# Two of the modulation steps moved to later places in TensorE's order

## The edit

The layer 1 product 0 is made at head 3 instead of head 0, and so its transposition at head 4 instead of head 1, on TensorE and on VectorE, which both read `MOD_AT`. On TensorE alone, the transposition of layer 0's row 5 is issued after the transpositions of `qn`, `ckv` and `kr` and ahead of the gate rows, instead of at the last gate tile. VectorE's own order for row 5 stays as it was.

```diff
-MOD_AT = {0: 0, 5: 1, 10: 2, 12: 3}
+MOD_AT = {3: 0, 5: 1, 10: 2, 12: 3}
...
                 if n == 13:
                     mod_product(0, 5, 7)
-                if n == 15:
-                    mod_turned(0, 5, 7)
             unit_turned(14)
...
             last.then_inc(*S.up("krT_mm"))
+            mod_turned(0, 5, 7)
             gate_rows(0)
             unit_turned(15)
```

## What the kernel has to compute

```python
cond = jax.nn.silu(c); cond_ctx = jax.nn.silu(c_ctx)
for i in range(DEPTH):                       # DEPTH = 2, D_MODEL = 1024
    sh, sc, gt = jnp.split(cond @ w_mod[i] + b_mod[i], 3, axis=-1)
    sh_c, sc_c, gt_c = jnp.split(cond_ctx @ w_mod[i] + b_mod[i], 3, axis=-1)
    h_lat = x * (1.0 + sc[:, None]) + sh[:, None]
    h_ctx = ctx * (1.0 + sc_c) + sh_c
    y_lat, y_ctx = mixer_i(h_lat, h_ctx, ...)  # i = 0: latent attention, i = 1: S5
    x = _layernorm(DEEPNORM_ALPHA * x + gt[:, None] * y_lat, ln_g[i], ln_b[i])
    ctx = _layernorm(DEEPNORM_ALPHA * ctx + gt_c * y_ctx, ln_g[i], ln_b[i])

def _mla_mixer(...):
    q_dn, kv_dn, k_rope, gate = jnp.split(h @ w_in, MLA_SPLITS, axis=-1)
    ckv = _rmsnorm(kv_dn, kv_norm)
    q = (_rmsnorm(q_dn, q_norm) @ w_uq).reshape(b, n, 16, 128 + 64)
    # scores of q (projected by w_uk, and rotated) with ckv and k_rope, softmax,
    # times ckv, then w_uv, times silu(gate), then w_out
```

## Baseline

| | before |
|---|---|
| median of 3 runs | 1564.42 us (1564.18 to 1565.56) |
| the profiled execution's own time | 1564.42 us |
| its span in the profile | 1562.5 us |
| TensorE matmul busy | 1499.3 us (96%) |
| VectorE busy | 872.9 us (56%) |
| ScalarE busy | 402.4 us (26%) |
| GpSimd busy | 565.9 us (36%) |
| chain that ended last | TensorE 90%, DMA 4%, VectorE 3%, ScalarE 1%, issue 1% |

### Its profile

How to read it: one execution, slowest core, us unless ns; L and a number is a source line. 1 busy time by engine, 2 the same in 40 slices (tenths; PEclk the granted TensorE clock), 3 DMA queues, 4 the chain that set the end, 5 groups by cost and what they waited for, 6 DMA issues and landing times.

```text
span 1562.5 us, 25477 instructions
## 1 busy us (share of the span) xinstructions
PE 1499.3 (96%) x10192; PEld 1127.4 (72%) x10192; DVE 872.9 (56%) x1745; ACT 402.4 (26%) x956; POOL 565.9 (36%) x412
## 2 busy tenths in 40 slices
PE   4999999999999999999998999999999999999998
PEld 3455556666655568898877888886788874688887
DVE  5879955454578978378576222253533332265642
ACT  1222243333312122332233011000223550232210
POOL 5013340000003303101103977783486201477774
PEclk9999999999999999999999999999999999999999
DMA  9856780130486636838585555554544123455441
GB/s 332 217 182 194 244 269 16 46 116 14 158 259 204 224 136 181 309 136 323 211 304 210 185 175 175 170 183 160 198 162 161 56 108 108 141 178 163 165 148 68
DMA packets 172605, 272.99 MB, mean 175 GB/s; under 512 B 51405, under 2 KB 85304, under 8 KB 171208
## 3 DMA queue, kind: packets, MB, share of 16 engines
q1 hardware_dynamic: 146096, 201.08, 38.1%
q0 software_dynamic: 16512, 42.49, 8.5%
q10 hardware_dynamic: 9880, 27.78, 4.9%
HBM read 228.26 MB, written 42.99 MB: 174 GB/s over the span
## 4 chain that ended last, share of the span: by engine, by line
PE 90%; DMA 4%; DVE 3%; ACT 1%; issue 1%; POOL 0%; SPq 0%; DVEq 0%; ACTq 0%; POOLq 0%
PE bank L499 84%; PE bank L502 6%; DMA memory<-in_w_mod 1%; DMA memory<-mc_scratch 1%; DMA memory<-in_mla_w_in 1%; DMA memory<-in_mla_w_uv 1%; DVE memory L2418 0%; DVE memory L2425 0%; DVE memory L2422 0%; DVE memory L2419 0%; DVE memory L2575 0%; ACT memory L1515 0%; ACT memory L1739 0%; DVE memory L2570 0%; ACT memory L1591 0%
## 5 line engine op out<-in xcount | busy, mean ns | idle before, releaser
L499 PE MATMUL bank<-memory 128*128 128x256 f32 (+8 forms) x9244 | 1402.3, 354 | 38.3 <-DMA memory<-in_w_mod 8.2
L499 PEld LDWEIGHTS bank<-memory 128*128 128x128 f32 (+4 forms) x9244 | 1021.8, 165 | 373.9 <-issue 246.1
L2784 POOL DMA_DIRECT2D mc_scratch<-memory x32 | 28.0, 876 | 498.9 <-DVE memory L2139 441.1
L502 PEld LDWEIGHTS bank<-memory 128*128 128x128 f32 (+1 forms) x948 | 107.9, 141 | 56.9 <-issue 33.6
L502 PE MATMUL bank<-memory 128*128 128x128 f32 (+1 forms) x948 | 124.3, 275 | 21.0 <-ACT memory L1359 9.0
L2823 POOL TENSOR_TENSOR memory<-memory 128x1024 f32<-128x1024 f32 (+1 forms) x34 | 80.9, 2380 | 143.0 <-PE bank L499 95.8
L2809 POOL DMA_DIRECT2D memory<-mc_scratch x32 | 17.3, 543 | 189.3 <-PE bank L499 189.3
L2825 POOL TENSOR_TENSOR memory<-memory 128x1024 f32<-128x1024 f32 (+1 forms) x34 | 81.0, 2382 | 2.7
L2790 POOL DMA_DIRECT2D k_scratch<-memory x128 | 76.5, 630 | 12.7 <-ACT memory L1432 12.3
L2828 POOL TENSOR_TENSOR memory<-memory 128x1024 f32<-128x1024 f32 (+1 forms) x34 | 80.0, 2353 | 2.7
L2826 POOL TENSOR_TENSOR memory<-memory 128x1024 f32<-128x1024 f32 (+1 forms) x34 | 80.5, 2368 | 0.0
(11 more groups left out here) (305 smaller groups left out, 1286.2 us busy)
## 6 DMA issues: line engine op xcount, KB each, us to landing
memory<-in_s_w_glu SPq DMA_DIRECT2D x32, 1024.0 KB, 7.6
memory<-in_w_mod SPq DMA_DIRECT2D x12, 2048.0 KB, 14.1
memory<-in_w_ffn_up SPq DMA_DIRECT2D x22, 1024.0 KB, 7.0
memory<-in_w_in SPq DMA_DIRECT2D x10, 2048.0 KB, 8.0
mc_scratch<-memory POOLq DMA_DIRECT2D x32, 512.0 KB, 4.5
mb_scratch<-memory ACTq DMA_DIRECT2D x32, 512.0 KB, 3.8
memory<-mb_scratch SPq DMA_DIRECT2D x32, 512.0 KB, 6.9
memory<-mc_scratch POOLq DMA_DIRECT2D x32, 512.0 KB, 6.3
```

Source lines behind the costliest of these rows:

```text
L499: return nc.tensor.matmul(o, l, r, start=start, stop=stop, skip_group_check=free)
L502: return nc.tensor.transpose(o, i, ident[0:n, 0:n])
L2784: pool.dma_start(mc_dram[u], over(mc[:, u % 3, GS:GS + 1], (144, 8), (1, P))).then_inc(*S.up("mc_out%d" % (u % 3), u, by=16))
```

## On the chip

The edit cost 0.53% of the run time.

| | before | after |
|---|---|---|
| median | 1564.63 us (4 runs, 1564.18 to 1565.56) | 1573.34 us (4 runs, 1572.1 to 1574.33) |
| ratio | | 1.0053, 95% interval 1.0041 to 1.0065 |
| span of the profiled execution | 1562.5 us | 1571.2 us |

The change makes the kernel slower by 0.53%, with an interval of 6.4 to 10.2 us; the medians are 8.7 us apart. All 17 executions of the changed kernel on record lie between 1569.28 and 1576.36 us, with a median of 1573.39. The direction was as forecast; the size was not: 1573.3 us lies above the range's end of 1571.5 us.

A forecast was written before the change was run, and what follows sets the result against it. The prediction took TensorE to bound the first layer's projection and attention, and later stages as well. Its terms, 3.4 + 1.9 = 5.3 us, gave 1569.7 us; it predicted 1569.5 us, with a range of 1567.0 to 1571.5 us.

The forecast's parts named there:

- The hold on VectorE: Layer 0, row 5's transposition: moved later, it delays VectorE's unit 15; TensorE's wait grows from 0.9 to about 4.3 us, plus 3.4 us.
- The reading of VectorE's old wait: Behind VectorE's unit 14, before the change: it idled 3.17 us until row 5's transposition released it at 204.40.
- The sum: Whole kernel: 3.4 us from the transposition plus 1.9 us from the product make 5.3 us, 1569.7 us.
- The product out of head 0: Attention, modulation row 0's product: leaving head 0 saves nothing, since TensorE waits there instead; in head 3 it adds 1.9 us.
- the two forecast terms: Row 5's later transposition, plus 3.4 us, and row 0's product moved from head 0 to head 3, plus 1.9 us.

## Looking back

### Why the direction was right and the size was not

**The hold on VectorE: right.** The forecast said that the row's transposition, placed behind those of qn, ckv and kr, would hold VectorE's unit 15 and lengthen TensorE's wait from 0.93 to about 4.3 us, plus 3.4 us. VectorE's wait grew from 3.17 to 6.67 us, TensorE's only from 0.93 to 3.73, as the gate rows ahead of it also began some 0.6 us later; together the start of unit 15's transposition slipped by 3.49 us.

**The reading of VectorE's old wait: incomplete.** The forecast read the 3.17 us of idle time before as a wait for this transposition alone. With VectorE's eight columns of the row moved behind unit 15, the unit still waited 2.96 us, for TensorE's multiplication of earlier units, which ends right there. The sum didn't suffer, since the new hold starts at the old release.

**The product out of head 0: right.** It had filled a wait for head 1's query behind head 0's softmax, so nothing was saved: the wait of 1.97 us came up in its place, and head 3 took 12.35 us with the product where a head without one takes 10.46. From the first query's product on, the move cost 2.0 us in the profile, against 1.9 forecast. With the product moved alone the kernel was slower by 0.17% (0.07 to 0.28%).

**The sum: wrong, because the clock was left out.** The forecast of 5.3 us priced the new waits by their length alone and put the slower clock behind them at nothing; this is the step that failed. A wait on TensorE can be dearer than its length: behind the 3.73 us of idling the granted clock was 0.50, the lower of its two levels (1.2 GHz), for the next 3.5 us and 0.70 for the 4 after that; the same eight transposition records took 1.97 us instead of 1.09, and 48 matmul records 6.65 instead of 4.76. That is 2.8 us of slower work; net it was 1.82 us in this profile, mostly because 0.79 us of waiting for the value weights went away with it. The forecast had that load move along and absorb nothing, which the profile doesn't bear out either. The Trainium skill states this behaviour (TensorE: Matmul & The Clock Gate, Part 1: The HAM clock gate): the half rate is the default and activity releases the array from it. The trace agrees, with 0.50 right behind the wait and 1.00 again once TensorE had worked on. The profile before had shown it too: a product tile behind a wait of 5.12 us took 3.23 us for 64 records, at a granted clock of 0.57, and the next one, on a running TensorE, 1.95 us. It also shows that the price is not certain: the tile behind a wait of 3.03 us took 1.96 us, and in the S5 stage the clock was 0.57 over 4 us behind a wait of only 1.90 us.

**What the miss is made of.** The change's profile was 8.7 us longer, 3.4 more than the forecast: 1.82 us are the clock, 0.74 stood there before the first changed instruction, 0.66 came in the S5 stage, and 0.2 are the two forecast terms, which measured 5.5 instead of 5.3. Run again on another chip, the change cost 7.4 us by the ratio and 7.7 by the medians, which is still more than forecast.

**What shows it.** With matmuls of no use put into both new waits, which left the waits for VectorE and ScalarE as long as they were, the records ran at full clock again (granted clock 1.00 from 209 to 250 us) and the kernel was slower than before by 0.31% (0.19 to 0.43%), 4.9 us, or 6.3 us by the medians; the forecast was 5.3. The change as it is was slower by 0.47% (0.30 to 0.64%), 7.4 us, on the same chip. In their traces the change lost 2.6 us against the filled kernel between unit 15's transposition and that of head 0's probabilities, all of it behind the two waits. The mean granted clock was 0.9921 for the change (8 executions) against 0.9952 (12 executions); the means are 0.0030 apart, with an interval of 0.0016 to 0.0044. The intervals of the two times overlap, so the size rests on the traces, not on the times.

**What the clock costs is not fixed.** With the transposition moved alone its fall behind a wait of the same 3.73 us cost 0.73 us, not 1.82, and with that wait filled the gain was only 0.2 us, because the load of the value weights then ended last (a wait of 1.32 us). With both waits filled that load landed earlier (a wait of 0.38 us), and the first query's product began 13.17 us after unit 15's transposition, against 14.16 in the change beside it. Behind the wait of 1.97 us the clock fell in the profiles of two executions (26 records in 8.81 us) and not in a third (7.12 us).

**The main cause** of the 8.7 us: a longer chain through VectorE's unit 15 to TensorE (3.5 us), a product moved from a wait into a full stream (2.0 us), and the lower clock behind the new waits (1.8 us in this profile, 2.6 in another, against the kernel with both waits filled). The largest is the first: VectorE's program has unit 15 behind the row's columns, so the whole unit waited for one small transposition that now came 3.5 us later. Moved one at a time, the transposition cost 0.29% (0.18 to 0.40%) and the product 0.17%, which together is 0.46% of the change's 0.53%. Of the rest, 0.74 us was there before the first changed instruction and 0.66 us came in the S5 stage, where the difference rose by 1.6 us, fell by 1.6 (the kernel before ran 112 records in 14.52 us at a lowered clock, the change in 12.89) and rose by 0.7. Executions of one kernel spread by several microseconds here (1562.4 to 1570.6 us over 27 runs of the kernel before), so these two are not put down to the change; whether a part of the 0.66 us belongs to it stays open, and so does what a single wait costs in the mean of many executions.

### What to carry to other kernels

When TensorE is the engine that sets the end, price a new wait twice: by its length, and by the work behind it at half clock; look in the profile for the same records behind an idle stretch, since the price may stand there already. Then take off what the next load or engine would have made it wait for anyway. Before a small step is moved, look for what is ordered behind it in another engine's program: here one small transposition held twelve VectorE operations, and through them TensorE for 3.5 us. Work that stands in a wait may be free only there: the product cost nothing in head 0 and 1.9 us in head 3.

### What the runs showed of the hardware

In two executions of the same changed kernel the same wait of 1.97 us was followed by a granted clock of 0.65 over the next 4.86 us in one and by 1.00 in the other. In the kernel before, a wait of 1.90 us was followed by 0.57 over 4 us, and one of 3.03 us by full clock. A wait of 4.27 us put the gate rows at 6.76 us instead of 3.74. With four matmuls of no use in the wait of 3.73 us the granted clock was 1.00 from 209 to 250 us.
